# Rope key of a compressed-latent attention kept as one stacked tile: two rope matmuls per score tile in place of three

### Which function is being tuned?

```python
c_kv = _rmsnorm(m_ckv, mla_kv_norm_g[l])
k_rope = _rope(m_kr, cos, sin)            # (B, S, 64), shared by the 8 heads
...
s = (jnp.einsum('bqhd,bkhd->bhqk', qn, k_nope)
     + jnp.einsum('bqhr,bkr->bhqk', qr, k_rope)).astype(jnp.float32) * scale
s = jnp.where(mask, s, -jnp.inf)
p = jax.nn.softmax(s, axis=-1).astype(v.dtype)
return jnp.einsum('bhqk,bkhv->bqhv', p, v)
```

### Which lines change?

The two halves are now added. ACT copies rows 64 to 127 of the rotated bank to rows 0 to 63 of `kr_raw` (two copies of 64x512), and DVE adds rows 0 to 63 of the bank (two adds of 64x512). Later ACT casts the 64 rows to rows 0 to 63 of the new tile `kr_both` (64x1024), and DVE writes the low part to rows 64 to 127 of the same tile (64x1024). PE's wait ahead of `key_head` 3 is now for the two adds. In a score tile the rope part is two matmuls: `kr_both` with `qr_hi` and `kr_both` with `qr_lo`; since the query's rope part stands in both halves of its rows, each adds high and low part of the key.

```diff
-        kr_hi = put("kr_hi", (P, S), R3 + 16384, F32R)
-        kr_lo = put("kr_lo", (P, S), R3 + 20480, F32R)
+        kr_both = put("kr_both", (P, S), R3 + 16384, F32R)
...
-            pe.wait_ge(sm["kr_lo_ok"], 2)
+            pe.wait_ge(sm["kr_rot_ok"], 2)
             key_head(3)
...
-                        pe.wait_ge(sm["kr_lo_ok"], 2)
+                        pe.wait_ge(sm["kr_lo_ok"], 1)
...
-                        three(ps(t + j)[:, 0:PAIR], kr_hi[:, js], kr_lo[:, js], qr_hi[:, cols], qr_lo[:, cols],
-                              False, True).then_inc(sm["mm"], 1)
+                        pe.matmul(ps(t + j)[:, 0:PAIR], kr_both[:, js], qr_hi[:, cols], start=False, stop=False)
+                        pe.matmul(ps(t + j)[:, 0:PAIR], kr_both[:, js], qr_lo[:, cols], start=False, stop=True).then_inc(sm["mm"], 1)
...
             for hf in range(2):
                 ac.wait_ge(sm["rot_ok"], hf + 1)
-                A.copy(kr_hi[:, halves[hf]], bank[PR_BANK[hf]]).then_inc(sm["kr_hi_ok"], 1)
+                A.copy(kr_raw[0:ROPE, halves[hf]], bank[PR_BANK[hf]][ROPE:P, :]).then_inc(sm["kr_up_ok"], 1)
 
             A.copy(parts[:, :, 0, :], own_x[:, :, :]).then_inc(sm["parts_hi"], 1)
             high(("w", WIN_W + GH - 1))
+            ac.wait_ge(sm["kr_rot_ok"], 2)
+            A.copy(kr_both[0:ROPE, :], kr_raw[0:ROPE, :]).then_inc(sm["kr_hi_ok"], 1)
...
             for hf in range(2):
-                ve.wait_ge(sm["kr_hi_ok"], hf + 1)
-                V.tensor_tensor(kr_lo[:, halves[hf]], bank[PR_BANK[hf]], kr_hi[:, halves[hf]].bitcast(F32), ALU.subtract).then_inc(sm["kr_lo_ok"], 1)
+                ve.wait_ge(sm["kr_up_ok"], hf + 1)
+                V.tensor_tensor(kr_raw[0:ROPE, halves[hf]], bank[PR_BANK[hf]][0:ROPE, :], kr_raw[0:ROPE, halves[hf]], ALU.add).then_inc(sm["kr_rot_ok"], 1)
...
             low(("w", WIN_W + GH - 1))
+            ve.wait_ge(sm["kr_hi_ok"], 1)
+            V.tensor_tensor(kr_both[ROPE:P, :], kr_raw[0:ROPE, :], kr_both[0:ROPE, :].bitcast(F32), ALU.subtract).then_inc(sm["kr_lo_ok"], 1)
             sums(2)
```

More of the change, by code:

```diff
@@ L521, in build_program @@
         names = ("split_hi split_lo slab_done win_k win_mm k_mm gate_up_hi gate_up_lo gate_w_ok gate_hi gate_lo kr_ev ckr_ev gate_mm gate_abs gate_min gate_ln sq_sum ss_mm ss_ev ckv_rs_ok pr_mm rot_ok "
-                 "kr_hi_ok kr_lo_ok ckv_ok ckv_hi_ok ckv_lo_ok scan_ok qf_ok dec_ok kt_ok mm ev_a ev_v "
+                 "kr_up_ok kr_rot_ok kr_hi_ok kr_lo_ok ckv_ok ckv_hi_ok ckv_lo_ok scan_ok qf_ok dec_ok kt_ok mm ev_a ev_v "
                  "mix_hi_ok mix_lo_ok half parts_hi parts_lo parts_bf cq_sum cq_rs_ok cq_ok angle_ok table_ok tr_hi att_masked att_hi_ok uk_hi qd_hi max_ok diag_ok sub_ok exp_ok "
```

### What does the profiler show before the change?

One profiled execution on the slowest core, in us unless ns is written; L12 is line 12 of the kernel. 1 busy time (PEld: TensorE's weight loads), 2 busy tenths in 40 slices (PEclk: granted clock), 3 DMA queues, 4 the chain that ended last, 5 costly groups with the idle time before them and its releaser, 6 DMA issues.

```text
span 499.0 us, 10834 instructions; the slowest of 8 cores (491.2 to 499.0 us)
## 1 busy us (share of the span) xinstructions
PE 455.2 (91%) x3654; PEld 427.9 (86%) x3654; DVE 318.1 (64%) x563; ACT 257.8 (52%) x509; POOL 34.1 (7%) x50
## 2 busy tenths in 40 slices
PE   1999999979899999999999999999399999977982
PEld 1888588869899999998999999999399999966982
DVE  2358679768444665353688787232569999988832
ACT  3346799247244544365624533101468888876613
POOL 0000100000000000000000000000003333440000
PEclk9999999999899999999999999999889999995995
DMA  7981101292855566534220205599459999889301
GB/s 197 276 298 44 49 36 43 71 292 103 248 200 186 171 221 215 197 98 150 93 85 1 85 3 167 190 314 343 167 160 305 331 322 322 284 274 305 152 1 42
DMA packets 26004, 87.89 MB, mean 176 GB/s; under 512 B 2736, under 2 KB 4912, under 8 KB 25952
## 3 DMA queue, kind: packets, MB, share of 16 engines
q1 hardware_dynamic: 23856, 85.21, 52.3%
q10 hardware_dynamic: 2096, 2.00, 1.5%
HBM read 86.67 MB, written 0.52 MB: 175 GB/s over the span
## 4 chain that ended last, share of the span: by engine, by line
PE 70%; DVE 11%; DMA 7%; ACT 5%; issue 5%; DVEq 0%; SPq 0%; ACTq 0%
PE psum_all L741 13%; PE psum_all L643 12%; PE psum_all L645 12%; PE psum_all L644 12%; PE psum_all L738 11%; PE psum_all L745 5%; DMA raw<-w_own 3%; DMA raw_r<-w_own 3%; DVE s_max L1424 2%; DVE psum_all L1347 1%; ACT conv_v L1188 1%; PE psum_all L914 1%; DVE conv_g L1527 1%; DMA raw<-xT 1%; DVE mix_lo_own L1319 1%
## 5 line engine op out<-in xcount | busy, mean ns | idle before, releaser
L643 PE MATMUL psum_all<-x_hi,ws_hi 128*128 128x512 f32 x112 | 44.7, 399 | 10.5 <-DVE ws_lo L1226 10.5
L644 PE MATMUL psum_all<-x_hi,ws_lo 128*128 128x512 f32 x112 | 44.3, 395 | 0.0
L645 PE MATMUL psum_all<-x_lo,ws_hi 128*128 128x512 f32 x112 | 44.2, 395 | 0.0
L1209 POOL TENSOR_TENSOR f_sb<-conv_v,conv_g 128x128 f32<-128x128 f32 x22 | 18.3, 830 | 344.0 <-ACT conv_g L1179 342.8
L643 PE MATMUL psum_all<-att_hi,ws_hi 128*128 128x260 f32 x128 | 37.5, 293 | 2.2 <-DVE q_rope L1399 2.2
L644 PE MATMUL psum_all<-att_hi,ws_lo 128*128 128x260 f32 x128 | 36.9, 288 | 0.0
L645 PE MATMUL psum_all<-att_lo,ws_hi 128*128 128x260 f32 x128 | 36.8, 288 | 0.0
L643 PEld LDWEIGHTS psum_all<-x_hi,ws_hi 128*128 128x128 f32 x112 | 21.5, 192 | 16.0 <-issue 11.6
L738 PE MATMUL psum_all<-parts,mix_hi_own 128*128 128x260 f32 x219 | 34.5, 293 | 0.6 <-DVE mix_lo_own L1319 0.2
L1319 DVE TENSOR_TENSOR mix_lo_own<-raw,mix_hi_own 128x1024 bf16<-128x1024 f32 (+2 forms) x29 | 29.7, 1029 | 2.0 <-ACT mix_hi_own L950 1.3
L738 PEld LDWEIGHTS psum_all<-parts,mix_hi_own 128*128 128x128 f32 x219 | 28.5, 188 | 1.8 <-issue 1.7
(11 more groups left out here) (280 smaller groups left out, 1277.0 us busy)
## 6 DMA issues: line engine op xcount, KB each, us to landing
raw<-w_own SPq DMA_DIRECT2D x88, 512.0 KB, 5.2
raw_r<-w_own SPq DMA_DIRECT2D x46, 512.0 KB, 6.5
raw<-xT SPq DMA_DIRECT2D x8, 512.0 KB, 7.8
raw<-w_win SPq DMA_DIRECT2D x7, 512.0 KB, 5.4
raw<-x_tok SPq DMA_DIRECT2D x7, 512.0 KB, 3.6
raw_parts<-w_own SPq DMA_DIRECT2D x5, 512.0 KB, 4.4
own_x<-xT ACTq DMA_DIRECT2D x1, 520.0 KB, 16.0
pos_i<-pos ACTq DMA_DIRECT2D x1, 512.0 KB, 11.6
```

Source lines behind the costliest of these rows:

```text
L643: pe.matmul(ps_out, w_h, m_h, start=start, stop=False)
L644: pe.matmul(ps_out, w_l, m_h, start=False, stop=False)
L645: return pe.matmul(ps_out, w_h, m_l, start=False, stop=stop)
L1209: nc.gpsimd.tensor_tensor(f_sb[:, i, :], conv_v[i % 2][:, :], conv_g[i % 2][:, :], ALU.mult).then_inc(sm["f_ok"], 1)
```

### What were the times without the change?

| | us |
|---|---|
| median of 3 runs (lowest, highest) | 500.49 (499.56, 500.61) |
| the profiled execution's own time | 500.64 |
| its span on the slowest core (core 1), first to last instruction | 499.0 |
| spans of the 8 cores | 491.2 to 499.0 |

### Faster or slower?

Faster: a run takes 0.62% less time than it did.

The changed kernel took **497.5 us** (median of 4 runs, 497.23 to 497.91), beside 500.55 for the kernel before in the same comparison (4 runs, 499.56 to 501.44): a ratio of 0.9938, 95% interval 0.992 to 0.9956. The profiled execution took 497.23; core 1 is the slowest in it, as before, with a span of 495.1 against 499.0. All rows here are core 1's unless another is named.

What follows compares the result with a forecast made beforehand. It took PE to bound each score group, and DVE or PE in turn where the softmax maximum comes back. Savings 0.96 + 0.39 + 0.96 + 0.77 = 3.08 us, cost 0: 500.64 less 3.08 is 497.56, stated as 497.5; range 496.0 to 499.3.

Steps and rivals of the forecast that it cites:

- One matmul: PE's score groups: each matmul costs a step of 0.1196 us, so eight fewer save 0.96 us a group.
- Group 0: Score group 0 up to `mt` 0: `s_max` moves with the last matmul, so all 0.96 us count.
- Group 1: Score group 1 up to `mt` 1: 0.39 us count, the other 0.57 become a new PE wait behind `s_max`.
- Group 2: Score group 2 up to `mt` 2: with a slack of 1.57 us, all 0.96 us count.
- Group 3: Score group 3 up to `mt` 3: `gla_rs` comes earlier until DVE's sum is late next; 0.77 us count.
- Cost: 0, hidden by the key heads: Early stage: the added ACT cast and DVE subtraction cost 0, with 2.3 us of cover; without it, 1.22 us.
- The start of `cq` and of group 0 should stand where they stood: Sign in the changed profile: no shift of these starts, the idle before `mix_lo_x` shrinking by 1.2 us.
- The full saving: Rival: nothing holds back at `mt` 1 or `mt` 3, so 3.83 us count and the time is 496.8; 7%.
- The early cover: Rival: key heads end earlier, `cq` waits for `mix_lo_own`, up to 1.22 us are added, giving 498.8; 4%.
- The late weights: Rival, 313 to 352: transfers set the pace; 500.6 if all is lost (5%), 499.1 if half (4%).
- The clock: Rival: PE's clock falls at the new `mt` 1 wait, score group 2 takes 6.7 us more, giving 504.2; 4%.

Runs made afterwards that it cites:

- e4: The changed kernel with a third rope matmul put back in score group 1 only; 0.9924 of the kernel before.
- e3: The changed kernel with ACT's table for the exponential loaded early, at step `mt` 0; 0.9918 of the kernel before.
- e5: The changed kernel with one rope matmul per score tile, the product with `qr_lo` left out; 0.9884 of the kernel before.
- e9: The changed kernel with DVE's `s_max` and `s_sum` reductions each done as three operations on halves; 0.9868 of the kernel before, 0.9872 when run again.
- e6: The changed kernel with DVE's new subtraction into rows 64 to 127 of `kr_both` done twice; 0.9948 of the kernel before.
- e7: The kernel before with one small DVE memset added well ahead of the first `q_sum` addition; 0.9989 of the kernel before.
- e11: The kernel before with eight small DVE memsets added ahead of the first `q_sum` addition; too few times to tell a ratio.
- e10: The kernel before with one small DVE memset added right behind the first `q_sum` addition; too few times to tell a ratio.

### Why was the prediction right, and where it was not?

The time, 497.5, came out as forecast, and by the forecast's mechanism: up to `mt` 3 the distances gave 3.16 for its 3.08. That the time met the forecast to the tenth is luck, since the interval of the ratio is 1.8 us wide. On core 1 another 0.53 came from a place that the sum put at zero; 0.38 of it is steady, the rest is scatter.

- **One matmul** (0.1196 a step, 0.96 a group): right. The step after is 0.119 and group 0 gave 0.96; with eight matmuls more or less, group 1 of e4 is 0.94 longer than that of e3, and group 0 of e5 1.00 shorter than the changed kernel's. The isolated gap from the Trainium skill's page TensorE: Matmul & The Clock Gate, section Back-to-back issue gap, with which the sum was 2.94, was further off.
- **Group 0** (0.96): right, 0.96.
- **Group 1** (0.39, the rest a new wait): right in mechanism and size, 0.41. The wait was forecast as 0.57 of idle; the row says 0.32. e3 and e9, where nothing waits, put the true loss at 0.49.
- **Group 2** (0.96): right, 0.95, and e5 found the end of its slack: DVE comes next after another 0.59.
- **Group 3** (0.77): the term was mis-sized, 0.84. I subtracted the end of the sum's row from the next start, but DVE's next instruction starts 0.13 before that row ends (282.54 + 3.96 = 286.50, against 286.37). That makes 0.90; the 0.06 between this and 0.84 is not accounted for.
- **"Cost: 0, hidden by the key heads"**: the prices and the cover were right, the cover a little smaller than the 2.3 of the forecast. Of some 2.1 us the new steps used 1.3 to 1.4, and e6 found 0.75 left. What failed is the sign "The start of `cq` and of group 0 should stand where they stood": DVE's gap in front of `q_sum` is 0.38 shorter on every core (e7). The remaining 0.15 on core 1, 0.12 of it already there at the start of `cq` (95.12 and 95.00), can't be told from scatter: `cq` starts between 93.91 and 96.91 on the eight cores of the kernel before.
- **The rivals.** The full saving is out by the distances, since 0.49 is held back at `mt` 1 and 0.12 at `mt` 3. The early cover held. The late weights were not the pace on core 1; on core 4 some 0.5 us are lost to a chain that goes through a weight transfer, so this rival holds in a small part, and more so for the faster kernel of e9. The clock of core 1 stayed 1.00 from 222 to 238 and from 309 to 348, and the wait at `mt` 1 did not lower it: in the windows of the changed kernel from 235.47 to 254.33 and from 254.33 to 272.69, below, it is 1.00. The swing of the clock that the prediction cites from the Trainium skill, page TensorE: Matmul & The Clock Gate, section A second HAM failure mode: psum-queue depth-cycling, did not show here.

```profile
235.47:254.33 18.86, 18.54 (x153) 18.26 (x153) 14.49 (x11) 8.96 (x17) 0.00 (x0) 1.00 0.17 56
254.33:272.69 18.36, 18.36 (x153) 18.24 (x154) 15.31 (x14) 7.89 (x16) 0.00 (x0) 1.00 0.18 59
```

By core 1 of the two traces the changed kernel is 3.7 us earlier at `mt` 3 (296.81 to 293.12): 3.16 by the distances and 0.53 by the start, which scatters. By the medians it is 3.05 in one comparison, and 3.1 by the ratio of the other. Both intervals hold 3.16 as well as 3.7 (0.9926), so whether the steady 0.38 arrives at the end stays open.

### What carries over to other kernels?

Price a saving on the busiest engine at each place where another engine's result comes back, and note how far that one was behind: that slack caps the gain there, and it says which engine to shorten next (here a DVE reduction, worth 3.0 us up to `mt` 3, nearly as much as the 32 matmuls). For work that is added under cover, measure the cover up to the first consumer, not the idle time that lies behind it. And compare where the stretch begins, not only how long it is, and on all cores: a shift ahead of the edit is not explained by the edit's own sum, and may be scatter.

### What did the runs show of the hardware that was not expected?

- **The PE waits in these rows are 0.16 us too short.** A matmul's row of 260 columns runs for 0.28 while the next one starts 0.12 after it; where none follows, the tail of 0.16 is counted as busy. The rows said 1.13, 0.32 and 1.04 at `mt` 0, 1 and 3. With 0.16 more each they are 1.29, 0.48 and 1.20; e9, which took the waits away, gained 1.30, 0.49 and 1.20.
- **One more DVE instruction ahead made a gap at a fixed place 0.38 us shorter** on every core, a subtraction in the changed kernel, a memset in e7 and eight of them in e11; behind the place a memset did not (e10). What in the engine makes the gap is not settled. The Trainium skill, page Runtime: NRT & Kernel Launch, section Instruction fetch mechanics, tells that an engine's instructions are fetched in blocks, and calls the cost of crossing into the next one mostly hidden; it is a candidate that no run here shows.
- **On DVE these instructions on 64 rows cost what 128 rows cost**: 1.27 against 1.28 for two of 512 columns, 1.22 against 1.22 for one of 1024, also where the result goes from rows 0 to 63 to rows 64 to 127.
